# Depthwise convolution of a 1,024-channel layer: one 128-channel tile moved from the matmul engine to ScalarE and GpSimd

**Profiler page.** The page is one execution under the profiler, slowest core; times in us unless marked ns, Lnnn a source line. Parts: engine busy times, 40 slices in busy tenths (PEclk is TensorE's granted clock), DMA queues, the critical chain, the costliest instruction groups (busy, mean ns, idle before and its releaser), DMA issues.

```text
span 2304.6 us, 31201 instructions
## 1 busy us (share of the span) xinstructions
PE 2293.6 (100%) x12392; PEld 1931.1 (84%) x12392; DVE 1602.0 (70%) x1717; ACT 1232.3 (53%) x1381; POOL 88.6 (4%) x139
## 2 busy tenths in 40 slices
PE   9999999999999999999999999999999999999998
PEld 7888888888887788888888888888888887888887
DVE  7768666875668765686776568887656668877565
ACT  6546445473456743565554456545544656546444
POOL 0000030200000000000000001000000000000000
PEclk9999999999999999999999999999999999999999
DMA  7545654644543454544555554354554544454543
GB/s 279 187 169 209 240 201 186 209 173 182 204 170 146 164 197 182 200 171 176 201 206 201 194 197 151 147 201 183 178 210 167 225 174 160 165 209 176 197 167 145
DMA packets 71274, 432.17 MB, mean 188 GB/s; under 512 B 11584, under 2 KB 11904, under 8 KB 25344
## 3 DMA queue, kind: packets, MB, share of 16 engines
q1 hardware_dynamic: 59040, 400.80, 45.5%
q0 software_dynamic: 11984, 29.82, 4.4%
q10 hardware_dynamic: 144, 0.07, 0.0%
HBM read 428.66 MB, written 6.16 MB: 189 GB/s over the span
## 4 chain that ended last, share of the span: by engine, by line
PE 97%; DVE 1%; ACT 1%; DMA 0%; issue 0%; DVEq 0%; SPq 0%; ACTq 0%
PE pair L884 22%; PE acc L855 11%; PE acc L856 11%; PE acc L857 11%; PE pair L887 11%; PE pair L896 6%; PE pair L855 5%; PE pair L857 5%; PE pair L856 5%; PE pair L897 3%; PE pair L1036 1%; PE pair L937 1%; PE pair L1158 1%; PE acc L1358 1%; PE acc L1385 1%; PE acc L1374 1%
## 5 line engine op out<-in xcount | busy, mean ns | idle before, releaser
L2177 DVE TENSOR_TENSOR w_lo<-raw,w_hi 128x2048 fp32r<-128x2048 f32 (+1 forms) x397 | 862.3, 2192 | 104.8 <-ACT w_hi L1465 101.9
L1465 ACT ACTIVATE w_hi<-raw 128x2048 fp32r<-128x2048 f32 (+1 forms) x397 | 714.7, 1822 | 45.3 <-PE acc L857 39.0
L884 PE MATMUL pair<-act,w_hi 128*128 128x512 f32 x1920 | 602.6, 395 | 0.0
L887 PEld LDWEIGHTS pair<-act,w_lo 128*128 128x128 f32 x1920 | 360.7, 188 | 84.8
L887 PE MATMUL pair<-act,w_lo 128*128 128x256 f32 x1920 | 377.3, 278 | 0.0
L855 PE MATMUL acc<-w_hi,hid 128*128 128x512 f32 x848 | 332.0, 392 | 0.4 <-DVE hid L2230 0.4
L856 PE MATMUL acc<-w_lo,hid 128*128 128x512 f32 x848 | 330.4, 390 | 0.0
L857 PE MATMUL acc<-w_hi,hid 128*128 128x512 f32 x848 | 330.3, 390 | 0.0
L1642 ACT ACTIVATE gate<-pair 128x512 f32<-128x512 f32 x104 | 62.2, 598 | 454.4 <-PE pair L887 431.9
L884 PEld LDWEIGHTS pair<-act,w_hi 128*128 128x128 f32 x1920 | 295.4, 189 | 3.6
L2414 DVE TENSOR_TENSOR gate<-pair,gate 128x512 f32<-128x512 f32 x104 | 71.7, 690 | 251.7 <-ACT gate L1642 251.3
(11 more groups left out here) (336 smaller groups left out, 2779.7 us busy)
## 6 DMA issues: line engine op xcount, KB each, us to landing
raw<-weights SPq DMA_DIRECT2D x358, 1024.0 KB, 6.7
raw<-weights SPq DMA_DIRECT2D x44, 512.0 KB, 4.0
work<-bias_scratch POOLq DMA_DIRECT2D x32, 192.0 KB, 2.8
val<-gains POOLq DMA_DIRECT2D x11, 512.0 KB, 4.0
bias_scratch<-bias_rows POOLq DMA_DIRECT2D x4, 1024.0 KB, 19.3
hid<-u_rows POOLq DMA_DIRECT2D x20, 142.0 KB, 3.3
work<-ret_gn_w POOLq DMA_DIRECT2D x8, 256.0 KB, 5.4
work<-ret_gn_b POOLq DMA_DIRECT2D x8, 256.0 KB, 6.2
```

Source lines behind the costliest of these rows:

```text
L884: mm(tiles(o[:, 512 * n:512 * n + 512]), h[:, k, n * P:(n + 1) * P], both[:, :, k, :], start=k == 0, stop=False)
L887: last = mm(o[:, 512 * n:512 * n + SEQ], l[:, k, n * P:(n + 1) * P], both[:, 0, k, :], start=False, stop=k == KT - 1)
L1465: run(w_hi[slot][:, part], raw[slot][:, part], ACT.Copy).then_inc(hi_done, 1)
L2177: tt(w_lo[slot][:, part], raw[slot][:, part], w_hi[slot][:, part].bitcast(F32), ALU.subtract).then_inc(lo_done, 1)
```

**Timings so far.**

- time, median of 3 runs: 2305.89 us (2305.69 to 2305.9)
- profiled execution: its own time, and its span: 2306.4 us, 2304.6 us
- TensorE matmul busy: 2293.6 us (100%)
- VectorE busy: 1602.0 us (70%)
- ScalarE busy: 1232.3 us (53%)
- GpSimd busy: 88.6 us (4%)
- TensorE's share of the chain that ended last: 97%
- granted TensorE clock, mean: 1.000

**Computes.**

```python
def conformer_conv_mixer(xn, pw1_w, pw1_b, dw_w, dw_b, ln_w, ln_b, pw2_w, pw2_b):
    h = xn @ pw1_w + pw1_b
    a, gate = jnp.split(h, 2, axis=-1)
    h = a * jax.nn.sigmoid(gate)
    h = lax.conv_general_dilated(          # depthwise, 31 taps, causal
        h, dw_w[:, None, :], window_strides=(1,), padding=[(CONV_WIDTH - 1, 0)],
        dimension_numbers=('NWC', 'WIO', 'NWC'), feature_group_count=D_MODEL) + dw_b
    h = layer_norm(h, ln_w, ln_b)
    h = jax.nn.silu(h)
    return h @ pw2_w + pw2_b
```

**Change tried.** Tile 2 moves to VectorE in tile 1's place, and runs eight taps behind tile 0. Tile 1's 31 products are made by ScalarE, each into one of 16 buffers, and added one after the other by GpSimd. TensorE convolves tiles 3 to 7 alone. The stores to `u_rows` and the fetches from it are issued by ScalarE, between its other work. VectorE's centring and sums take six tiles at once, and the addition of pw2's bias comes later.

```diff
@@ -41,7 +41,7 @@
 TAPS = 31
 SHIFTS = 4
 STEPS = -(-TAPS // SHIFTS)
-STACKED_TILES = (2, 3, 4, 5, 6, 7)
+STACKED_TILES = (3, 4, 5, 6, 7)
 D_FF2 = 2816
 N_HEADS, N_KV, HEAD_DIM, WINDOW = 16, 4, 64, 128
 POOL_WINDOWS = (2, 4, 8, 16)
@@ -406,6 +406,8 @@
         out_stored = sem("out_stored")
         last_root = sem("last_root")
         taps_ready = sem("taps_ready")
+        tap_made = sem("tap_made")
+        tap_added = sem("tap_added")
         taps_in = sem("taps_in")
         stacked = [sem(f"stacked{i}") for i in range(4)]
         u_stored = sem("u_stored")
@@ -522,9 +524,13 @@
         C_B = work[:, 6784:7808]
         C_T = tiles(work[:, 8192:8704])
 
-        C_TAPS = work[:, 7808:8000].rearrange("p (n s) -> p n s", n=len(STACKED_TILES))
+        def tap_of(m):
+            at = (4352 if m % 16 < 8 else 8192) + SEQ * (m % 8)
+            return work[:, at:at + SEQ]
+
+        C_TAPS = work[:, 7808:7968].rearrange("p (n s) -> p n s", n=len(STACKED_TILES))
         C_EYE = work[:, 8064:8096]
-        C_STAT = work[:, 10240:16384].rearrange("p (n b s c) -> p n b s c", n=len(STACKED_TILES), b=SHIFTS, s=STEPS)
+        C_STAT = work[:, 10240:15360].rearrange("p (n b s c) -> p n b s c", n=len(STACKED_TILES), b=SHIFTS, s=STEPS)
         C_X = [region[:, SHIFTS * XW * i:SHIFTS * XW * (i + 1)].rearrange("p (b t) -> p b t", b=SHIFTS)
                for region, i in ((hid_both[:].rearrange("p h k t -> p (h k t)").bitcast(F32), 0),
                                  (hid_both[:].rearrange("p h k t -> p (h k t)").bitcast(F32), 1),
@@ -642,7 +648,7 @@
             for i, mixer_units in enumerate((14, 6, 8, 16)):
                 if i == 1:
                     loads(mixer_units - 1)
-                    sp.wait_ge(stacked[1], 2 * 16 * SHIFTS)
+                    sp.wait_ge(stacked[0], 2 * 16 * SHIFTS)
                     load()
                 else:
                     loads(mixer_units)
@@ -736,22 +742,14 @@
                         C_TAPS[:, n, :].unsqueeze(2).broadcast_to([P, SHIFTS * STEPS, block_n]),
                         ALU.mult).then_inc(taps_ready, 1)
 
-            def stack_tiles():
-
-                block_n = P // SHIFTS
-                for i in range(1, 4):
-                    pool.wait_ge(conv_gated, i + 1)
-                    pool.dma_start(u_rows[2 * i:2 * i + 2].rearrange("k p t -> p k t"),
-                                   C_U[:, 2 * i:2 * i + 2, :]).then_inc(u_stored, 16)
-                    pool.wait_ge(u_stored, 16 * i)
-                    for n in (2 * i - 2, 2 * i - 1):
-                        if n >= 4:
-                            p = CONV_PAIR + n - 4
-                            pool.wait_ge(drained[p % 2], p // 2 + 1)
-                        for j in range(SHIFTS):
-                            pool.dma_start(C_X[n % 4][block_n * j:block_n * (j + 1), :, :],
-                                           u_rows[STACKED_TILES[n], :, j:j + XW].rearrange("(b c) t -> c b t", b=SHIFTS)
-                                           ).then_inc(stacked[n % 4], 16)
+            def sum_taps():
+
+                for m in range(1, TAPS):
+                    pool.wait_ge(tap_made, m + 1)
+                    if m > 1:
+                        pool.wait_ge(tap_added, m - 1)
+                    nc.gpsimd.tensor_tensor(C_Y[:, 1, :], C_Y[:, 1, :] if m > 1 else tap_of(0), tap_of(m),
+                                            ALU.add).then_inc(tap_added, 1)
 
             retention(0)
             gain_row(4)
@@ -768,7 +766,7 @@
             fetch(C_EYE, tables["stacked_eye"], taps_in)
             stationaries()
             gain_row(FFN1_CHUNKS)
-            stack_tiles()
+            sum_taps()
             gain_row(6)
             region_free()
             fetch(S_MASK, tables["sb_mask"])
@@ -1166,20 +1164,19 @@
                 unit_f()
                 unit_f()
                 uses = [convolve(n) for n in range(3)]
-                assert uses[0] == CONV_PAIR
                 await_drained(uses[1])
                 o = open_pair()
-                for k in (2, 3):
-                    last = mm(o[:, 0:SEQ], C_MEAN, C_Y[:, k, :], start=k == 2, stop=k == 3)
+                for k in (3, 4):
+                    last = mm(o[:, 0:SEQ], C_MEAN, C_Y[:, k, :], start=k == 3, stop=k == 4)
                 last.then_inc(pair_full, 1)
-                uses += [convolve(n) for n in range(3, 6)]
+                uses += [convolve(n) for n in range(3, 5)]
                 o = open_pair()
                 pe.wait_ge(summed, 1)
                 mm(o[:, 0:SEQ], C_MEAN, C_T[:, 0, :], start=True, stop=False)
                 mm(o[:, 512:512 + SEQ], C_MEAN, C_SQ[:, 0, :], start=True, stop=False)
-                await_drained(uses[5])
+                await_drained(uses[4])
                 mm(o[:, 0:SEQ], C_MEAN, C_Y[:, 7, :], start=False, stop=True).then_inc(mean_ready, 1)
-                pe.wait_ge(squared, 4)
+                pe.wait_ge(squared, 3)
                 mm(o[:, 512:512 + SEQ], C_MEAN, C_SQ[:, 7, :], start=False, stop=True).then_inc(pair_full, 1)
                 keep_busy(ident[:], 24)
                 pieces = []
@@ -1831,6 +1828,36 @@
                                    ACT.Sigmoid, bias=colv("pw1_b", KT + 2 * i + t))
                     last.then_inc(done, 1)
 
+                def make_taps(first, end):
+
+                    act.wait_ge(conv_gated, 1)
+                    for m in range(first, end):
+                        if m == 16:
+                            act.wait_ge(tap_added, 1)
+                        elif m > 16:
+                            act.wait_ge(tap_added, m - 16)
+                        src = C_U[:, 1, m:m + SEQ]
+                        if m == 0:
+                            ins = run(tap_of(m), src, ACT.Identity, scale=colv("dw_w", 1), bias=colv("dw_b", 1))
+                        else:
+                            ins = run(tap_of(m), src, ACT.Identity, scale=colv("dw_w", KT * m + 1))
+                        ins.then_inc(tap_made, 1)
+
+                def store_rows(i):
+
+                    act.wait_ge(conv_gated, i + 1)
+                    act.dma_start(u_rows[2 * i:2 * i + 2].rearrange("k p t -> p k t"),
+                                  C_U[:, 2 * i:2 * i + 2, :]).then_inc(u_stored, 16)
+
+                def stack(n, i):
+
+                    block_n = P // SHIFTS
+                    act.wait_ge(u_stored, 16 * i)
+                    for j in range(SHIFTS):
+                        act.dma_start(C_X[n % 4][block_n * j:block_n * (j + 1), :, :],
+                                      u_rows[STACKED_TILES[n], :, j:j + XW].rearrange("(b c) t -> c b t", b=SHIFTS)
+                                      ).then_inc(stacked[n % 4], 16)
+
                 def square(first, n=1):
                     run(C_SQ[:, first:first + n, :], C_Y[:, first:first + n, :], ACT.Square).then_inc(squared, 1)
 
@@ -1843,23 +1870,37 @@
                 gate_unit(0, o, done)
                 split_piece(S.u + 1, 1)
                 S.split += 1
+                make_taps(0, 8)
                 o, done, _ = result()
                 gate_unit(1, o, done)
-                o, done, _ = result()
+                store_rows(1)
+                next_unit()
+                make_taps(8, 22)
+                o, done, _ = use()
                 gate_unit(2, o, done)
-                o, done, _ = result()
+                stack(0, 1)
+                store_rows(2)
+                next_unit()
+                stack(1, 2)
+                stack(2, 2)
+                make_taps(22, TAPS)
+                o, done, _ = use()
                 gate_unit(3, o, done)
-                for k in (2, 3, 4):
+                store_rows(3)
+                stack(3, 3)
+                for k in (3, 4, 5):
                     o, done, _ = use(False)
                     await_pair()
+                    if k == 4:
+                        stack(4, 3)
                     run(C_Y[:, k, :], o[:, 0:SEQ], ACT.Identity, bias=colv("dw_b", k)).then_inc(done, 1)
                 o, done, _ = use(False)
                 await_pair()
                 run(C_NEG, o[:, 0:SEQ], ACT.Copy, scale=-D / (2 * P)).then_inc(done, 1)
                 load_table(WITH_SQRT)
                 act.wait_ge(centred, 1)
-                square(0, 5)
-                for k in (5, 6, 7):
+                square(0, 6)
+                for k in (6, 7):
                     use(False)
                     await_drained(S.p - 1)
                     square(k)
@@ -2615,24 +2656,32 @@
                     ins.then_inc(vec, 1)
                     dve.wait_ge(vec, S.due("vec") - 1)
 
-                def convolve(first, second, between={}):
-
-                    for m in range(TAPS):
+                def tap(k, m):
+
+                    if m == 0:
+                        return ts(C_Y[:, k, :], C_U[:, k, 0:SEQ], colv("dw_w", k), colv("dw_b", k), ALU.mult, ALU.add)
```

(55 more changed lines are left out.)

**Predicted.** TensorE was taken to bound the stage; after 3.5 us saved, slowed VectorE would end the moments 8 to 12 us late, taken as 7.5 for GpSimd's pauses: 2313.5 us, range 2303.5 to 2325.

**Effect.** Run time went up by 0.59%.

The kernel became slower: 2319.41 us median (2319.3 to 2319.45) against 2305.89 us, a ratio of 1.0059 with a 95% interval of 1.0046 to 1.0071, or 13.5 us.

A forecast was written before the change was run, and what follows sets the result against it.

The forecast's parts named there:

- The main cause: GpSimd's 30 additions, 20 to 24 us, slow VectorE to some 0.57 of its pace, moving the last gating to 448 to 453 us.
- What the change removes: On TensorE, one tile of 64 matmuls, about 3.5 us, was all the change could remove.
- The way of the delay: ScalarE hands the delay on: the last store's round trip precedes tile 3's eviction, for whose buffer the third convolution waits.
- ScalarE's part: ScalarE stands still until each gating to store; without slower taps the third convolution starts about 5 us late.
- the discount at the end: At the moments, 7.5 us was taken from 8 to 12 us late, since GpSimd doesn't add without pauses.
- the sum: Without slower VectorE taps, third convolution about 5 us late, moments 2.5 us later after 3.5 us saved; with them, 8 to 12.
- The slowdown on top of that: VectorE beside GpSimd's additions over 20 to 24 us would lose 9 to 10 us; moments 8 to 12 late, not 2.5.
- a long subtraction: A VectorE subtraction beside GpSimd took 3.97 us instead of 2.25, giving VectorE some 0.57 of its pace.
- The way to the other side: Small additions hardly disturb VectorE, ScalarE's queue issues quickly: 3.5 us kept whole, 2302.4 us; faster by over 0.2% given 0.1.

**Why the prediction was right, and where its sizes were off.**

**The main cause** was the one forecast: GpSimd's additions slow VectorE, whose taps had no room, and with them the last gating (VectorE's multiplication for the last two tiles), which TensorE's later convolutions wait for. Beside the additions a tap (one multiply-add on 256 columns) took 0.96 us, in their pause 0.48 us, and the last gating came at 451.5 instead of 437.9 us. With the additions cut to one column (which leaves tile 1's sum out) and all else left, the kernel took 2312.86 instead of 2319.41 us: alone, 6.6 of the 13.5 us. With the row transfers on SyncE's queue as well, so that ScalarE no longer waits for VectorE's gatings to issue them, the same cut was worth 11.3 us (2321.22 to 2309.9 us).

**What the change removes** was right in size: one convolution is 3.5 us of TensorE. It didn't show in the time, since TensorE then waited 11.0, 1.8 and 0.7 us, and its second convolution took 5.91 us at a lowered clock.

**The way of the delay** was right: the prediction let the last gating hold up the last store's round trip (3.1 us), the fetch issues on ScalarE and, behind them, the eviction of tile 3, for whose buffer the third convolution waits. The chain that ended last goes exactly through these. The 11 us wait ahead of the second convolution, the largest idle row in the trace, isn't on it: with the ScalarE gating that ends it moved forward, the second convolution started 4.8 us earlier and the kernel took 2323.06 us, no less.

**The terms that were mis-sized** are ScalarE's part and the discount at the end. For taps that aren't slowed, the sum had the third convolution about 5 us late and the moments (mean and variance) ending 2.5 us late. With the additions cut to one column the 28 taps ahead of the last gating took 11.62 us, close to the 11.17 before, yet the third convolution started at 451.0 us, 8.4 late, the filler matmuls behind the moments 6.0 us late, and the kernel took 7.1 us more than before. The slowdown on top of that was sized well: the prediction gave it 5.5 to 9.5 us, it measured 6.6, and the last gating came at 451.5 us, inside the 448 to 453 forecast. Of a gating 10 to 15 us late the sum let 8 to 12 reach the moments; of the measured 13.7 us, 13.2 did.

From the 8 to 12 us, 7.5 were then taken, because GpSimd doesn't add without pauses. It did pause, 6.8 and 7.9 us, but outside the pauses VectorE lost more than the estimate: it was put at 0.57 of its pace, from a long subtraction, and sixteen taps at 0.80 us each, against 0.40, are 0.50. The additions took 30.7 us in all instead of 24. Nothing that was measured bears the discount out.

**The rest of the loss** is ScalarE's order: 14 products, 5.7 us, stand ahead of its gating of unit 2 (tiles 4 and 5), and nine more, with eight fetch issues at 0.45 us, ahead of that of unit 3 (tiles 6 and 7). With short additions and the transfers on SyncE's queue, putting both gatings ahead of the products took 2309.9 to 2305.25 us. Of this 1.4 us is TensorE's clock: tile 6's convolution had taken 5.06 us at a mean granted clock of 0.71 behind a wait of 3.0 us, and now took 3.66 us at 1.00 behind one of 1.1. The parts don't simply add: the transfers moved alone, with whole additions, cost 1.8 us more, as the additions then ran without a pause against 28 taps, which took 21.6 us. What both gatings ahead would give with whole additions wasn't run.

**The way to the other side**, 3.5 us kept whole at 2302.4 us, didn't come about even with additions of one column, the transfers on SyncE's queue and the gatings first: 2305.25 us. Two waits at the end of the stage took 2.4 us: one, by the times of the fetches, for tile 6's rows, the other for the last square, which ScalarE made behind a weight split whose load had been issued after those fetches.

**What to carry to other kernels.**

GpSimd wasn't a free engine beside VectorE here: before work with two inputs in SBUF goes there, look for a stretch of the trace where both run, and price VectorE's instructions at what they take there. Follow the chain, not the largest idle row: 11 us of waiting could be shortened by 4.8 us without a gain, because a later hand-off was set elsewhere. And work given to an engine that also releases buffers belongs behind the releases: with short additions and the transfers on SyncE's queue, putting two gatings ahead of the products was worth 4.7 us.

**What the runs showed of the hardware.**

Which of the two engines loses isn't fixed. With the transfers on SyncE's queue, an addition that came into a row of back-to-back taps took 5.9 us while 15 taps kept 0.47 us each; a few microseconds later, with additions of 0.73 us, the taps took 0.95 us. The Trainium skill, "SBUF — State Buffer", section "Who interferes with whom", says that a VectorE instruction with two SBUF inputs and a GpSimd instruction that reads SBUF exclude each other, and that the order of issue decides which of them is blocked. These rows agree with it in that the two slow each other and either can be the one that waits. Even additions of one column wait: one took 3.7 us in the run where only they were cut.

After the 11 us without matmuls, the granted clock over the second convolution was 0.61 on average, and it took 5.91 us instead of 3.66; from 445.7 to 451.5 us, the end of the wait and the first microsecond of that convolution, the clock stood at 0.50, the 1.2 GHz level. The windows view of the kernel after (busy time and count by engine, then clock, DMA share, GB/s):

```profile
445.70:451.50 5.80, 1.06 (x12) 0.69 (x16) 5.62 (x10) 4.60 (x12) 5.19 (x5) 0.50 0.31 65
...
450.40:456.40 6.00, 5.91 (x64) 3.08 (x64) 5.75 (x8) 0.00 (x0) 4.63 (x6) 0.61 0.15 52
```

Here it cost nothing, since the third convolution waited for the eviction anyway. With the transfers on SyncE's queue it did: the convolution behind 13.1 us without matmuls took 6.15 us at a mean granted clock of 0.58, and the next one followed it without a wait.
